# First x tiles transposed on chip, a third place for x blocks, masks on TensorE, two pooled store buffers, and the gate products moved behind down products

### Which function is being tuned?

```python
hn = rms_norm(h, g_mix_pre)
u, q, k, v = split(hn @ w_in)            # 4 x 512 columns
y_pool = pool_mixer(u, w_pool, pool_scale)      # trailing means over 2/4/8/16 tokens, 4 groups
o = stick_breaking_attention(q, k, v)           # 8 heads of 64
y_sb = per_head_rms_norm(o) * g_sb
h = h + rms_norm(concat[y_pool, y_sb] @ w_out, g_mix_post)
m = square(relu(rms_norm(h, g_mlp_pre) @ w_up)) @ w_down      # 4096 hidden
h = h + rms_norm(m, g_mlp_post)
h = h + sigmoid(h @ w_ple_gate) * rms_norm(p @ w_ple_proj, g_ple)

# stick breaking, per head; strictly causal: s < t
log_fail = where(s < t, log_sigmoid(-z), 0)     # z = q.k / 8
A[t, s]  = sigmoid(z) * exp(sum of log_fail over s < j < t)
o = A @ v
```

### What was edited?

The transposed halves 0 to 3 are no longer loaded. The first eight plain x tiles are cast to bf16 (even tiles on VectorE, odd ones on ScalarE), transposed on TensorE into Z (eight 128x128 transposes each) and evicted into the places of the halves; the order of the start is written out anew in `start_plan`, with the loads of tiles and weights interleaved. x blocks have three places instead of two. The diagonal masks of the first eight sequences, which were a maximum on VectorE, come from the mask product on TensorE that the other sequences had already, and that product has 64 rows instead of 32. A product with the last 32 rows of LV now uses all its 128 rows. The pooled mixer's output has two store buffers of its own, and its fills begin 7 steps into the last phase instead of 4. In the token stage the gate's transposes, the gate product and two norm items stand behind a down product instead of in front of it, and the last block's end is split in halves of 512 columns. The core of the diff:

```diff
...
+        if m >= 0:
+            out += [[(("u", m, part), 0.5) for part in range(4)]]
         if m + 2 <= 15:
             out += [[(("yp", m + 2), 0.3)]]
-        if m >= 0:
-            out += [[(("u", m, part), 0.5) for part in range(4)]]
...
+    def tile(n):
+        plan.items.extend([("x_cast", n), ("x_tr", n), ("x_ev", n), ("x_sq", n)] + [("root", n // 2)] * (n % 2))
...
+    tile(0)
+    weights(0)
+    tile(1)
+    tile(2)
+    fills(("v_mm", 0, 0))
+    tile(3)
+    fills(("v_mm", 0, 1))
+    tile(4)
+    fills(("v_mm", 1, 0))
+    tile(5)
+    fills(("v_mm", 1, 1))
+    tile(6)
+    fills(("v_mm", 2, 0))
+    tile(7)
+    fills(("v_mm", 2, 1))
+    plan.add(("rbc", 0))
+    fills(("v_mm", 3, 0))
+    plan.items.extend([("w_in", i) for i in range(8, 12)])
+    fills(("v_mm", 3, 1))
+    plan.flush()
+    plan.items.extend([("w_in", i) for i in range(12, 16)])
+    fills(("k_mm", 0, 0), ("k_mm", 0, 1), ("k_mm", 0, 2), ("k_mm", 0, 3))
+    plan.flush()
+    plan.add(("rbc", 1))
+    fills(("k_mm", 1, 0), ("k_mm", 1, 1), ("k_mm", 1, 2))
+    weights(2)
+    fills(("k_mm", 1, 3))
+    fills(("q", 0), ("q", 1))
...
-        late = 4 if self.s == 0 else 0
+        at = kk + SHARE[j]
+        late = 7 if self.s == 0 else 0
...
-        extra[2] += [("tr", "gate", old), ("ev", "gate", old)]
+        behind[2] += [("tr", "gate", old), ("ev", "gate", old)]
...
-        extra[6] += [("gate", old), ("sig", old)]
+        behind[6] += [("gate", old), ("sig", old)]
...
-        extra[2] += [("sq", "hid", new), ("rt", "hid", new)]
+        behind[2] += [("sq", "hid", new), ("rt", "hid", new)]
...
-        out += extra[q] + [("down", b, q)]
+        out += extra[q] + [("down", b, q)] + behind[q]
...
+    plan += [("gate", o - 1), ("sq", "mlp", o), ("rt", "mlp", o), ("stt", "mlp", o)]
+    plan += [("last_bf", 0), ("last_bf", 1), ("sig", o - 1), ("last_gate",), ("last_ev", 0), ("last_ev", 1),
+             ("gmul", o - 1), ("add", "ple", o - 1), ("store", o - 1)]
+    for hf in range(2):
+        plan += [("last_sig", hf), ("last_gmul", hf), ("last_store", hf)]
...
-        XTB = BIG[:, :].rearrange("p (r x) -> p r x", r=4)[:, :, 1024:2048]
+        XTB = [BIGB[:, :, 1024:2048], BIGB[:, :, 9216:10240]]
...
+        Y2 = [MS[:, 6936 + 512 * k:7448 + 512 * k] for k in range(2)]
...
+            for n in range(0, 1):
+                load_xs(n)
+            for k in range(0, 8):
                 load_w_in(k)
-            for n in range(4):
+            for n in range(1, 6):
                 load_xs(n)
-            for k in range(8, 24):
+            for k in range(8, 12):
+                load_w_in(k)
+            for n in range(6, 8):
+                load_xs(n)
+            for k in range(12, 24):
                 load_w_in(k)
...
-                    e0.dma_start(out=yscr[m][:, 0:512], in_=Y1).then_inc(d_yp, 16)
+                    e0.dma_start(out=yscr[m][:, 0:512], in_=Y2[m % 2]).then_inc(d_yp[m % 2], 16)
...
-                elif h >= 4:
-                    wait_pair(e, h // 2 - 2)
+                elif h >= 6:
+                    wait_pair(e, h // 2 - 3)
+                else:
+                    wait_cast(e, 7)
...
-                    nxt = c + 2 if c < 11 else c + 1
-                    if c != 11 and nxt < 16:
+                    nxt = c + 3 if c < 10 else c + 1
+                    if nxt < 16 and c not in (10, 11):
...
-                    add = t == 0 and s not in MASKED_LATER
+                    add = t == 0
...
-                            rows = slice(32 * hh, 32 * hh + 32)
+                            rows = slice(64 * hh, 64 * hh + 64)
...
+                elif kind == "x_tr":
+                    n = item[1]
+                    wait_cast(e, n)
+                    if n >= 4:
+                        e.wait_ge(s_xev[n % 2], n // 2 - 1)
+                    for kc in range(8):
+                        inst = e0.transpose(ZX[n % 4][:, kc * 128:(kc + 1) * 128], XB[n % 4][:, kc * 128:(kc + 1) * 128],
+                                            ident)
+                    inst.then_inc(s_xtr, 1)
...
+                elif kind == "last_gate":
+                    done(e, t_stt, "stt", "mlp", NM - 2)
+                    e.wait_ge(t_relu, 8 * NM)
+                    for part in range(2):
+                        e.wait_ge(t_lbf, part + 1)
+                        for kc in range(4 * part, 4 * part + 4):
+                            inst = e0.transpose(lastT[:, kc * 128:(kc + 1) * 128], hnC[:, kc * 128:(kc + 1) * 128],
+                                                ident)
+                        inst.then_inc(t_ltr, 1)
+                        e.wait_ge(t_lev, part + 1)
+                        for hf in range(2):
+                            for kc in range(4 * part, 4 * part + 4):
+                                inst = e0.matmul(BGA[:, hf * 512:(hf + 1) * 512], lhsT=h2T[:, kc, :],
+                                                 rhs=WGT[:, kc, hf * 512:(hf + 1) * 512],
+                                                 start=(kc == 0), stop=(kc == 7))
+                            if part == 1:
+                                inst.then_inc(t_lgate, 1)
...
+                elif kind == "x_cast" and item[1] % 2 == 1:
+                    n = item[1]
+                    e.wait_ge(d_xs[n % 4], 16 * (n // 4 + 1))
+                    if n >= 4:
+                        e.wait_ge(s_xtr, n - 3)
+                    e0.activation(out=XB[n % 4], in_=xs[n % 4], func=AF.Copy).then_inc(s_xca, 1)
...
+                elif kind == "x_ev" and item[1] % 2 == 1:
+                    n = item[1]
+                    e.wait_ge(s_xtr, n + 1)
+                    e0.activation(out=xt_own(n), in_=ZX[n % 4].rearrange("p (r a t) -> p r a t", r=4, a=2),
+                                  func=AF.Copy).then_inc(s_xev[1], 1)
...
-                    e.wait_ge(d_yp, 16 * (15 - m))
+                    if m < 15:
+                        wait_fill(e, "yp", m + 1)
...
+                    if m < 14:
+                        e.wait_ge(d_yp[m % 2], 16 * ((15 - m) // 2))
+                    else:
+                        e.wait_ge(s_fix, 7)
+                    e0.activation(out=Y2[m % 2], in_=bank[:, :], func=AF.Copy).then_inc(out_sem, 1)
...
-                elif kind == "mask":
-                    _, k, b = item
-                    e.wait_ge(s_f, 4 * k + 4)
-                    if k == 0:
-                        e.wait_ge(d_msk, 16)
-                    own = F[k % 3][64 * b:64 * b + 16, 1:9, :].rearrange("p j (h b t) -> p j h b t", h=2, b=2)[:, :, :, b, :]
-                    e0.tensor_tensor(out=own, in0=own,
-                                     in1=MK[64 * b:64 * b + 16].unsqueeze(2).to_broadcast([16, 8, 2, 128]),
-                                     op=ALU.max).then_inc(s_mask, 1)
...
+                    if (which, b) == ("mlp", NM - 1):
+                        last = H[b % 3]
+                        done(e, t_add, "add", "mix", b)
+                        done(e, t_bf, "bf", "hid", b)
+                        for hf in range(2):
+                            cols = slice(512 * hf, 512 * hf + 512)
+                            e0.scalar_tensor_tensor(out=lastM[:, cols], in0=Z[b % 2][:, cols], scalar=norm_cols(u)[2],
+                                                    in1=GAIN[v % 2][:, cols], op0=ALU.mult,
+                                                    op1=ALU.mult).then_inc(t_lstt, 1)
+                            e.wait_ge(t_lstt, hf + 1)
+                            e0.tensor_tensor(out=last[:, cols], in0=last[:, cols], in1=lastM[:, cols],
+                                             op=ALU.add).then_inc(t_ladd, 1)
+                        continue
...
```

More of the change, by code:

```diff
@@ L56, in last_step @@
     return max(k for k in range(NS) if sequence(k) == q)
-MASKED_LATER = (7, 6)
-def masks_up_to(k):
-    return sum(2 for i in range(k + 1) if STEPS[i][2] == 0 and STEPS[i][0] in MASKED_LATER)
 def totals_before(k):
@@ L118, in outs @@
     if kind == "k_mm":
-        last = item[2] == 3 and item[1] > 0
+        last = item[2] == 3 and item[1] > 1
         return [("k_mm_out",) + item[1:3]] + ([("xt_free", item[1])] if last else [])
     if kind == "q":
-        return [("q_out", item[1])] + ([("xt_free", 0)] if item[1] == 0 else [])
+        return [("q_out", item[1])] + ([("xt_free", item[1])] if item[1] < 2 else [])
     if kind == "u":
@@ L197, in start_plan, with weights, fills @@
 def start_plan(plan):
[L198 to L210, removed]
+    def tile(n):
+        plan.items.extend([("x_cast", n), ("x_tr", n), ("x_ev", n), ("x_sq", n)] + [("root", n // 2)] * (n % 2))
+    def weights(k):
+        plan.items.extend([("w_in", i) for i in range(8 * k, 8 * k + 8)])
+    def fills(*names):
+        for name in names:
+            for part in range(4):
+                plan.add(name + (part,))
+    tile(0)
[26 more added lines that the diff above has]
+    fills(("q", 0), ("q", 1))
+    plan.flush()
```

(79 more changed lines are left out.)

108 lines of the change are left out of this document (60 added, 48 removed).

### Where does the old version spend its time?

How to read it: one execution, slowest core, us unless ns; L and a number is a source line. 1 busy time by engine, 2 the same in 40 slices (tenths; PEclk the granted TensorE clock), 3 DMA queues, 4 the chain that set the end, 5 groups by cost and what they waited for, 6 DMA issues and landing times.

```text
span 1779.3 us, 40516 instructions; the slowest of 8 cores (1764.9 to 1779.3 us)
## 1 busy us (share of the span) xinstructions
PE 1549.5 (87%) x14344; PEld 843.7 (47%) x14344; DVE 1185.0 (67%) x1949; ACT 1019.0 (57%) x1447; POOL 355.9 (20%) x526
## 2 busy tenths in 40 slices
PE   2798889998899898988869878799999999999996
PEld 0443444443343343434324334466666666666663
DVE  1357888889999989999978868434434443443443
ACT  1366677877878877878768868233333233323331
POOL 2111222331332323333231221210100000010000
PEclk9899999999999989999989989699999999999998
DMA  9773423455253325232364344452222222222220
GB/s 204 204 150 76 94 58 75 99 85 87 74 81 68 86 38 87 45 56 39 70 99 103 76 129 146 115 147 68 79 70 76 98 80 70 68 80 69 80 73 36
DMA packets 94467, 157.40 MB, mean 88 GB/s; under 512 B 22528, under 2 KB 64064, under 8 KB 92224
## 3 DMA queue, kind: packets, MB, share of 16 engines
q1 hardware_dynamic: 72624, 109.71, 20.1%
q0 software_dynamic: 21648, 45.10, 16.9%
HBM read 187.26 MB, written 29.39 MB: 122 GB/s over the span
## 4 chain that ended last, share of the span: by engine, by line
PE 60%; DVE 10%; ACT 9%; issue 9%; POOL 4%; DMA 4%; SPq 3%; DVEq 0%; ACTq 0%; POOLq 0%
PE BG L1247 10%; PE Z L1261 10%; PE PX L1220 6%; PE Z L1155 6%; PE BG L1006 5%; PE BG L1019 4%; ACT FT L1436 4%; PE PX L1285 3%; PE PX L976 3%; DVE MS L1633 2%; DVE XT L1669 2%; PE PX L1179 2%; ACT FT L1470 2%; DMA yscr<-XT 2%; PE PX L1185 2%
## 5 line engine op out<-in xcount | busy, mean ns | idle before, releaser
L1436 ACT ACTIVATE FT<-Z 128x1024 f16<-128x1024 f32 x576 | 569.3, 1028 | 148.6 <-PE PX L1220 81.1
L1491 ACT ACTIVATE MS<-BG 128x512 f32<-128x512 f32 x128 | 76.4, 597 | 337.0 <-PE BG L1247 336.8
L1220 PE MATMUL PX<-FT,BIG 128*64 128x256 f16 x2304 | 245.2, 297 | 17.5 <-DVE FT L1648 7.1
L1247 PEld LDWEIGHTS BG<-MS,BIG 128*128 128x128 bf16 x4096 | 241.9, 98 | 31.2 <-issue 1.5
L1247 PE MATMUL BG<-MS,BIG 128*128 128x128 bf16 x4096 | 252.0, 220 | 1.1 <-DVE MS L1573 1.1
L891 POOL COPY MS<-MS 128x4 f16<-128x4 f16 x112 | 128.2, 1145 | 569.1 <-DVE MS L1633 569.0
L1155 PE MATMUL Z<-MS,BIG 64*128 64x256 bf16 x2304 | 214.5, 282 | 25.3 <-ACT FT L1436 24.5
L1633 DVE TENSOR_TENSOR_SCAN MS<-PX,MS 128x520 f16<-128x520 f16 x144 | 177.8, 1234 | 66.4 <-PE PX L1179 64.4
L1706 DVE TENSOR_TENSOR FT<-MS 128x512 bf16<-128x512 f32 x64 | 44.3, 692 | 217.8 <-ACT MS L1491 217.8
L1220 PEld LDWEIGHTS PX<-FT,BIG 128*64 128x64 f16 x2304 | 111.9, 112 | 150.1 <-issue 129.2
L1155 PEld LDWEIGHTS Z<-MS,BIG 64*128 64x128 bf16 x2304 | 77.4, 95 | 159.1 <-issue 151.3
(11 more groups left out here) (161 smaller groups left out, 2207.1 us busy)
## 6 DMA issues: line engine op xcount, KB each, us to landing
BIG<-xkp SPq DMA_DIRECT2D x64, 512.0 KB, 4.6
FT<-g_post SPq DMA_DIRECT2D x47, 512.0 KB, 3.9
XT<-xtp POOLq DMA_DIRECT2D x20, 512.0 KB, 7.7
wuscr<-w_up POOLq DMA_DIRECT2D x32, 256.0 KB, 4.9
wdscr<-w_down POOLq DMA_DIRECT2D x32, 256.0 KB, 4.1
BIG<-wuscr SPq DMA_DIRECT2D x2, 4096.0 KB, 17.1
BIG<-wdscr SPq DMA_DIRECT2D x2, 4096.0 KB, 19.4
BIG<-w_in SPq DMA_DIRECT2D x24, 256.0 KB, 11.6
```

Source lines behind the costliest of these rows:

```text
L1220: inst = e0.matmul(OB[lo:hi, :], lhsT=FVP[pr][:, at + lo:at + hi], rhs=F[k % 3][:, slot, hh * 256:(hh + 1) * 256], start=(t == 0 and part ...
L1247: inst = e0.matmul(BG[r % 2][:, i * 128:(i + 1) * 128], lhsT=WUP[:, kc, (4 * q + i) * 128:(4 * q + i + 1) * 128], rhs=hnT[b % 2][:, kc, :] ...
L1436: e0.activation(out=F[k % 3][:, 1 + 2 * a:3 + 2 * a, :].rearrange("p j (h t) -> p j h t", h=2), in_=Z[n % 2][:, :].rearrange("p (h j t) -> ...
```

### How fast was the old version?

| what | before |
| --- | --- |
| time, median of 3 runs (lowest to highest) | 1791.09 us (1778.05 to 1799.35) |
| the profiled execution's own time | 1780.79 us |
| its span, slowest core | 1779.3 us |
| busy: PE, PEld, DVE, ACT, POOL | 87%, 47%, 67%, 57%, 20% |
| 0 to 45 us: PE busy, DMA share, granted clock | 11.38 us, 0.97, 0.92 |
| 45 to 90 us: the same | 32.45 us, 0.77, 0.85 |
| 260 to 1200 us: PE busy, DVE busy, clock | 815.76 us, 804.11 us, 0.94 |
| 1300 to 1750 us: PE busy, clock | 429.91 us, 1.00 |
| 1750 to 1780 us: PE busy, clock | 13.67 us, 0.78 |
| 0 to 110 us, queue of the plain loads (q1) | 16.86 MB, 55.2% of 16 engines' time |
| 0 to 110 us, queue of the casting loads (q0) | 4.75 MB, 29.6% of 16 engines' time |

### What happened to the run time?

Run time went down by 4.4%.

The kernel after the change takes 1700.74 us (median of 4 runs), the kernel before 1784.57 us with a fourth run beside it. The ratio is 0.9559, with a 95% interval of 0.9533 to 0.9585.

A forecast was written before the change was run, and what follows sets the result against it. Four stretches, each with another limit, mostly TensorE waiting for loads, stores or VectorE: minus 25, 18, 2, 22 and 6 make minus 73, taken as minus 61 from 1791 us, giving 1730 us, range 1703 to 1762 us.

The forecast's parts named there:

- Token stage: Token stage: a 1.7 us down product covers TensorE's 15.1 and 10.0 us waits for the multiply-add; minus 22 us.
- Start: Kernel start: four dropped transposed loads and values of both pairs projected first bring first scores from 96.7 to 71 us; minus 25.
- only a few us of work stand behind the last weights: Kernel start: values of both pairs are projected while key and query weights arrive, leaving little work afterwards; part of minus 25 us.
- Pooled mixer: Pooled stage: two buffers and a start three steps later remove most of 14.1 and 9.6 us waits; minus 18 us.
- Masks: Attention stage: sixteen mask operations leave VectorE for TensorE; minus 2 us.
- End: Last block's serial stretch, 1758.4 to 1776.2 us: cut in halves and filled by an older gate product; minus 6 us.
- The discount of 12 us: Whole kernel: some gain comes back where a wait hid another, so minus 73 was taken as minus 61 us.
- The rival: Denser TensorE granted clock 0.90 in attention (plus 42 us) and token stage (plus 50): about 1821 us; slower had chance 0.04.

### Why was the prediction right in its direction and low in its size?

The time fell because TensorE waited less, in the token stage, at the start, in the attention phases and at the end; 71 of the 82 us that the slowest core's span lost are idle time of TensorE. The largest share, 29.6 us of 78 (the cores' median), is the token stage: a down product whose inputs are ready now stands in front of the transposes and of the gate product, which wait for VectorE. The forecast was 1730 us, minus 61; measured were 1700.7 us, minus 84 against the runs beside it (1784.57) or minus 79 by the ratio (0.9559).

- **Token stage: right in its mechanism, too small.** The prediction said that a down product in front of the transposes and the gate covers VectorE's multiply-add, for 22 us. It gave 29.6 us, and TensorE is busy for 450.0 of 450 us there, where it was busy for 429.9. With that order alone put back, the stretch took 604.8 us in place of 575.0, and the kernel 1729.4 us. The term was taken from the list of waits (25 us, rounded down), but each listed wait is about 0.16 us short, because 32 matmuls are shown as 1.95 us and the next product starts after 1.79 us; by the distance between starts a block lost 2.04 us, 38.81 to 36.77 us.
- **Start: right in its mechanism, too large.** Forecast were 25 us and the first scores at 71 us; measured 19.4 us and 77.2 us. With the transposed halves loaded again, the first activation came at 92.5 us, against 79.0: dropping four loads is worth 13.5 us, by plain tiles that land 13.7 us earlier and key products that begin 13.4 us earlier. The step that failed is "only a few us of work stand behind the last weights". Key products begin at 49.0 us, once key weights are cast, and 28 us of TensorE's work lie between them and the first scores: key and query products of both pairs, and most of the third pair's first values. Even behind the query weights, cast by 63.0 us, there are 14 us. The clock helped, which the forecast did not count: up to the first activation it was 0.89 to 0.98 on the eight cores before and is 0.98 to 1.00 after.
- **Pooled mixer: the sum was wrong.** Forecast were 18 us, from 14.1 us of waits for stores plus 9.6 us for the first load. Both were read on the slowest core; the eight cores had 9.4 to 14.9 and 4.3 to 9.6 us. The phase lost 9.6 us. In the new kernel, with both parts put back, it took 245.2 us against 240.4, so they are worth about 4.8 us together and the rest of the 9.6 is open. Two buffers without the later start made it 251.4 us; the later start without the two buffers made it 269.5 us. The step that failed is adding the two waits as if the phase got shorter by each. Both are gone, and both had stood in the path: the step with the first load went from 13.8 to 5.6 us, and the one with the longest store wait takes 8.9 us with two buffers against 15.8 with one. But with two buffers, and the order of the fills that came with them, seven other steps took 1.4 to 3.4 us more. And with the later start and one buffer the store waits grow to 30.4 us, since three stores are then issued 0.5 to 5.0 us behind 4 MB weight loads on the same queue.
- **Masks: too small.** Two us were forecast for 16 operations, without a look at their length. Each takes 1.21 us on VectorE, 19.4 us in all; with them back on VectorE the two phases took 4.9 us longer. A part of that is the clock, whose mean in the second phase is 0.94 to 0.98 with these masks on VectorE and 1.00 without.
- **End: right in its size, not in its place.** Six us were forecast for the last block's serial stretch, by halves and by an older gate product that fills it. That stretch, from the last squares on, lost 2.1 us; the other 5.4 of the 7.5 came in front of it, where the gate product had stood. No run undid the end, so this is read from the two traces alone.
- **The discount of 12 us** for waits that hide each other was wrong as a whole: the sum of the terms (73) was nearer to the 78 measured. That the total came near is in part luck: the start and the pooled mixer gave less than their terms, the token stage and the attention phases more.
- **The rival was the clock**, 0.90 in both stages if TensorE became denser. The token stage runs 100% busy at 1.00, and 260 to 1100 us shows 0.93 (0.94 before, to 1200 us). It did not happen; in the first 225 us the clock went the other way, as said above. The forecast held no gain for that.

Open: the five middle phases lost 5.0 us, 2.3 of them in the first of the five, on every core (95.0 to 92.7 us). The first sequences' masks, the dropped loads and the pooled mixer are ruled out, since none of the runs that undid them moves these phases. Left are the third place for x blocks, the mask product of 64 rows and the product with LV that now uses all its rows. None was tried alone.

### What carries over to other kernels?

On an engine that is the limit, take the cost of a wait from the starts of the products around it, not from the list of waits; and when an item of 1 to 2 us waits for another engine each round, look for independent work of that length to put in front of it. A wait that is taken away is not a gain of its length: look which step gets longer for it. Here the start of the work and the width of the buffer had to be changed together, and each alone made the phase no shorter than it was before. When data has to be loaded twice in two layouts while the queues are full, making one from the other on idle engines pulls everything behind it forward, and what that is worth ends where the engine's own work becomes the chain.

### What was not expected of the hardware?

- An operation of VectorE on 16 partitions x 2048 took 1.21 us, and one of 512 elements 0.42 us on 32 partitions as on 128: in these rows only the length per partition counts.
- A chain of matmuls is shown about 0.16 us longer than the distance to the next one (1.95 us for 32 matmuls that take 1.79 us), so idle times between them come out that much short.
- At the start of after TensorE has a clock of 1.00 from 0 to 45 us at 20.7 us busy, with 64 transposes among them; before it had 0.92 at 11.4 us busy.
- A store of 128 KB was issued 1.7 us behind a load of 4 MB on the same queue, and ScalarE, which writes its buffer next, waited for it until 16.7 us after its issue; the median store landed after 1.7 us. The 4 MB loads' own median is 18.7 and 21.6 us in that run.
